# Sliding-window averages formed by small matrix products while projections are computed, instead of by adds on GpSimd between two stages

**Trace summary.** How to read it: one execution, slowest core, us unless ns; L and a number is a source line. 1 busy time by engine, 2 the same in 40 slices (tenths; PEclk the granted TensorE clock), 3 DMA queues, 4 the chain that set the end, 5 groups by cost and what they waited for, 6 DMA issues and landing times.

```text
span 2213.1 us, 34922 instructions
## 1 busy us (share of the span) xinstructions
PE 1997.6 (90%) x12264; PEld 1058.5 (48%) x12264; DVE 1108.6 (50%) x2245; ACT 537.1 (24%) x1006; POOL 290.9 (13%) x335
## 2 busy tenths in 40 slices
PE   6999968999999789999599999599999996999992
PEld 3555535666666533333155555256666664333330
DVE  2564647666666542323135564666666664333324
ACT  1111114344444211111111111244444441111110
POOL 0000006111111111212000000331111111111110
PEclk9999979999999989999899999699999997999996
DMA  6101040311121579999721210412121106999996
GB/s 243 48 38 47 38 149 33 115 58 57 58 75 48 192 292 388 385 401 397 291 94 70 85 57 29 162 61 92 59 75 57 57 29 254 360 399 398 382 364 268
DMA packets 90977, 370.89 MB, mean 168 GB/s; under 512 B 14320, under 2 KB 15472, under 8 KB 72432
## 3 DMA queue, kind: packets, MB, share of 16 engines
q1 hardware_dynamic: 72432, 314.49, 37.5%
q0 software_dynamic: 13824, 33.58, 3.9%
q10 hardware_dynamic: 4608, 21.37, 2.3%
HBM read 323.25 MB, written 62.91 MB: 174 GB/s over the span
## 4 chain that ended last, share of the span: by engine, by line
PE 69%; issue 12%; DVE 8%; DMA 7%; ACT 1%; POOL 1%; SPq 0%; DVEq 0%; POOLq 0%; ACTq 0%
PE PS L714 17%; PE PS L987 12%; PE PS L895 9%; PE PS L1003 6%; DMA work<-h_dram,work 6%; PE PS L821 4%; PE PS L724 3%; PE PS L843 2%; PE PS L856 2%; PE PS L824 2%; PE PB L834 2%; PE PA L834 1%; DVE work L1492 1%; PE PA L976 1%; DMA qreg<-y_dram 1%
## 5 line engine op out<-in xcount | busy, mean ns | idle before, releaser
L987 PE MATMUL PS<-wreg,work 128*32 128x512 f32 x1920 | 284.4, 596 | 0.0
L1289 DVE COPY work<-PB 128x512 f32<-128x512 f32 (+1 forms) x232 | 157.4, 678 | 249.2 <-PE PB L758 107.4
L714 PE MATMUL PS<-wreg 128*128 128x512 f32 (+2 forms) x640 | 237.9, 525 | 2.3 <-DVE wreg L1289 2.3
L895 PE MATMUL PS<-wreg,work 128*128 128x512 f32 x512 | 227.5, 598 | 0.7
L987 PE MATMUL PS<-qreg,work 128*32 128x512 f32 x1152 | 227.7, 597 | 0.0
L1492 DVE CUSTOM_DVE_ANT_0 work<-PS,wreg 128x1024 f32<-128x1024 f32 x128 | 152.6, 1220 | 97.4 <-PE PS L821 97.3
L1152 ACT ACTIVATE work<-work,mn 128x1024 f32<-128x1024 f32 x128 | 146.8, 1147 | 190.7 <-DVE mn L1492 189.2
L714 PE MATMUL PS<-wreg,work 128*128 128x512 f32 (+2 forms) x480 | 178.3, 524 | 0.0
L714 PEld LDWEIGHTS PS<-wreg 128*128 128x128 f32 x640 | 118.6, 190 | 103.2 <-issue 88.5
L987 PEld LDWEIGHTS PS<-wreg,work 128*32 128x32 f32 x1920 | 75.5, 110 | 173.8 <-issue 169.1
L1707 DVE TENSOR_TENSOR work<-work,PS 128x256 f32<-128x256 f32 x48 | 20.2, 422 | 269.7 <-ACT work L1222 269.7
(11 more groups left out here) (203 smaller groups left out, 2821.9 us busy)
## 6 DMA issues: line engine op xcount, KB each, us to landing
wreg<-in_w_gate SPq DMA_DIRECT2D x40, 1024.0 KB, 8.0
wreg<-in_w_up SPq DMA_DIRECT2D x40, 1024.0 KB, 11.3
wreg<-in_w_down SPq DMA_DIRECT2D x40, 1024.0 KB, 12.8
qreg<-in_w_gate SPq DMA_DIRECT2D x24, 1024.0 KB, 6.7
qreg<-in_w_up SPq DMA_DIRECT2D x24, 1024.0 KB, 9.0
qreg<-in_w_down SPq DMA_DIRECT2D x24, 1024.0 KB, 13.3
out<-work SPq DMA_DIRECT2D x32, 512.0 KB, 2.7
wreg<-in_alibi SPq DMA_DIRECT2D x16, 1024.0 KB, 5.5
```

The lines of the kernel that those rows point to most:

```text
L714: t = pe.matmul(PS[:, c * HALF:c * HALF + w], hT1[odd][:, k, :], win[:, k, c0:c0 + w], start=(k == 0), stop=(k == KD - 1))
L895: t = pe.matmul(OUT[half], catT[:, k, :], wo[:, k, half * HALF:(half + 1) * HALF], start=(k == 0), stop=(k == 5))
L987: m = pe.matmul(GU[rows, :].rearrange("p (m n) -> p m n", m=2), gT[r][:, k, rows], gate_up_of(home(expert_in(t, b), g))[:, :, k, :], start ...
L1289: t = dve.tensor_copy(dst, src)
```

**Starting point.**

- median of 3 runs: 2212.63 us (2211.37 to 2216.6)
- the profiled execution: 2214.87 us, span 2213.1 us
- TensorE busy: 1997.6 us, 90% of the span
- VectorE busy: 1108.6 us, 50%
- ScalarE busy: 537.1 us, 24%
- GpSimd busy: 290.9 us, 13%
- chain that ended last: TensorE 69%, issue 12%, VectorE 8%, DMA 7%, GpSimd 1%
- mean granted clock of TensorE: 0.957
- stage 1 of layer 0, 54 to 326 us: TensorE 253.75 of 272 us, VectorE 148.52
- head of stage 2 of layer 0, 328 to 385 us: TensorE 47.56 of 57 us, VectorE 39.89, GpSimd 39.96

**Computes.**

```python
for l in range(2):
    proj = rms_norm(x, g1[l]) @ w_in[l]                   # 1024 x 2144
    dq, dk, dv, cq, ckv, kr, pu = split(proj)             # pu: 1024 x 256
    o_diff = diff_attention(norm(dq), norm(dk), dv)       # 4 heads, two softmaxes each
    o_mla = mla_attention(norm(cq) @ w_uq, norm(ckv) @ w_ukv, rotate(kr))
    # the pooling mixer; group g has 64 channels and window w = WINDOWS[g]
    lo, hi = clip(t - w // 2, 0, 1023), clip(t + w // 2 - 1, 0, 1023)
    pooled[:, g] = (sum of pu[lo..hi, g]) / (hi - lo + 1) - pu[:, g]
    o_pool = (pooled[:, g] @ pool_w[l, g]) * pool_scale[l]
    x = x + concat(o_diff, o_mla, o_pool) @ w_out[l]
    x = x + top2_of_32_experts(rms_norm(x, g2[l]))
```

**Change tried.** The pooled values leave stage 1 ready. Before the first layer VectorE builds four band matrices `band` (128 tokens in, 144 tokens out, entries 1/w inside the window, less 1 on the diagonal) and, for the first and last 8 tokens of the sequence, `edges`, whose entries hold the shorter windows' shares. `turn_rest` then multiplies each group's 64 channels (as the stationary operand) with its band: a tile gives 144 columns, 8 beyond it on each side, and VectorE adds them to `put` instead of copying 128. The first and the last tile take two pieces per group, one of 8 columns. `put` is set to zero in stage 3 for the next layer. `pool_windows`, its buffers, the loads of `inv_count` and the semaphores `pooled` and `inv_loaded` are gone; the barrier between the stages stays, and so does the order of the work around it. On TensorE the first two tiles of stage 1's loop are written out ahead of it.

```diff
-            def turn_rest():
+            def pool_rows(first, last):
+                if first:
+                    return lambda g: ((PAD, edges[:, 0, g, :]), (2 * PAD, band[:, g, 2 * PAD:SPAN]))
+                if last:
+                    return lambda g: ((0, band[:, g, 0:P]), (P, edges[:, 1, g, :]))
+                return lambda g: ((0, band[:, g, :]),)
+
+            def turn_rest(first=False, last=False):
 
                 pe.wait_ge(s.tb_free, tb.next())
+                pieces = pool_rows(first, last)
                 for c in range(2):
-                    t = pe.transpose(PB[:, c * P:(c + 1) * P], pj[:, O_PU + c * P:O_PU + (c + 1) * P], ident)
+                    for part in range(len(pieces(0))):
+                        for h in range(2):
+                            at, weights = pieces(2 * c + h)[part]
+                            ch = O_PU + c * P + h * 64
+                            t = pe.matmul(PB[h * 64:(h + 1) * 64, c * SPAN + at:c * SPAN + at + weights.shape[1]],
+                                          pj[:, ch:ch + 64], weights, start=True, stop=True)
...
+                pe.wait_ge(s.band_ready, 1)
+                body(1, False, True)
+                body(0, False)
                 steady(pe)
-                with n.loop(pe, "p1", 0, NT // 2 - 1):
+                with n.loop(pe, "p1", 1, NT // 2 - 1):
...
-                keep(put[:, :, bass.ds(i * P + PAD, P)], PB[:, 0:2 * P].rearrange("p (c t) -> p c t", c=2))
+                here = put[:, :, bass.ds(i * P, SPAN)]
+                dve.wait_ge(s.tb_full, tb.next())
+                dve.tensor_tensor(here, PB[:, 0:2 * SPAN].rearrange("p (c t) -> p c t", c=2), here, ALU.add).then_inc(s.tb_free, 1)
+                mine.next()
...
+            def make_bands():
+                row, off = qreg[:, 0:SPAN], qreg[:, SPAN:2 * SPAN]
+                same, inside = qreg[:, 2 * SPAN:3 * SPAN], qreg[:, 3 * SPAN:4 * SPAN]
+                shares = flat(qreg, 4 * SPAN, (2, PAD))
+                steps = [0]
+
+                def made(ins):
+                    ins.then_inc(s.band_step, 1)
+                    steps[0] += 1
+                dve.wait_ge(s.band_loaded, 16)
+                made(dve.tensor_scalar(off, row, cst[:, K_P:K_P + 1], float(PAD), ALU.subtract, ALU.subtract))
+                dve.wait_ge(s.band_step, steps[0])
+                made(dve.tensor_scalar(same, off, 0.0, None, ALU.is_equal))
+                for g, w in enumerate(WINDOWS):
+                    dve.wait_ge(s.band_step, steps[0])
+                    made(dve.tensor_scalar(inside, off, float(w // 2), None, ALU.is_le))
+                    dve.wait_ge(s.band_step, steps[0])
+                    made(dve.scalar_tensor_tensor(inside, off, float(1 - w // 2), inside, ALU.is_ge, ALU.mult))
+                    made(dve.tensor_scalar(shares[:, 0, :], row[:, 0:PAD], float(w // 2), float(w), ALU.add, ALU.min))
+                    made(dve.tensor_scalar(shares[:, 1, :], row[:, 0:PAD], -1.0, float(PAD + w // 2), ALU.mult, ALU.add))
+                    dve.wait_ge(s.band_step, steps[0])
+                    made(dve.tensor_scalar(shares[:, 1, :], shares[:, 1, :], float(w), None, ALU.min))
+                    dve.wait_ge(s.band_step, steps[0])
+                    made(dve.reciprocal(shares, shares))
+                    made(dve.scalar_tensor_tensor(band[:, g, :], inside, 1.0 / w, same, ALU.mult, ALU.subtract))
+                    dve.wait_ge(s.band_step, steps[0])
+                    for k, at in enumerate((PAD, P)):
+                        made(dve.tensor_tensor(edges[:, k, g, :], inside[:, at:at + PAD], shares[:, k, :], ALU.mult))
+                        dve.wait_ge(s.band_step, steps[0])
+                        m = dve.tensor_tensor(edges[:, k, g, :], edges[:, k, g, :], same[:, at:at + PAD], ALU.subtract)
+                        if g < len(WINDOWS) - 1 or k == 0:
+                            made(m)
+                m.then_inc(s.band_ready, 1)
...
             dve.wait_ge(s.consts_loaded, 22)
+            make_bands()
             with dve.Fori(0, DEPTH) as layer:
...
-            def pool_windows():
-
-                lo, hi = slice(0, 64), slice(64, P)
-                add = lambda o, a, b: do(pool.tensor_tensor(o, a, b, ALU.add))
-                N = PAD + SEQ + PAD
-                add(pool_a[:, :, 1:N], put[:, :, 0:N - 1], put[:, :, 1:N])
-                add(pool_b[hi, 0, 2:N - 1], pool_a[hi, 0, 1:N - 2], pool_a[hi, 0, 3:N])
-                add(pool_b[:, 1, 2:N - 1], pool_a[:, 1, 1:N - 2], pool_a[:, 1, 3:N])
-                add(pool_a[:, 1, 4:N - 3], pool_b[:, 1, 2:N - 5], pool_b[:, 1, 6:N - 1])
-                add(pool_b[hi, 1, 8:N - 7], pool_a[hi, 1, 4:N - 11], pool_a[hi, 1, 12:N - 3])
-                pool.wait_ge(s.inv_loaded, inv.next(4))
-                for c in range(2):
-                    for part, buf in ((lo, pool_a), (hi, pool_b)):
-                        w, u = buf[part, c, PAD:PAD + SEQ], put[part, c, PAD:PAD + SEQ]
-                        do(pool.tensor_tensor(w, w, invc[part, c, :], ALU.mult))
-                        do(pool.tensor_tensor(u, w, u, ALU.subtract))
-                pool.sem_inc(s.pooled, 1)
...
                 def body(first, last):
-                    if first:
-                        pool_windows()
-                    else:
+                    if not first:
                         rsqrt(20, 1)
                     norm_diff()
...
                 gather(2, 0)
+                do(pool.memset(put[:, :, :], 0.0))
...
                 body(0, 0, True, False)
-                sp.wait_ge(s.pooled, pooled.next())
-                steady(sp)
                 load_expert(sp, layer, 0, 0, gu_loaded[0], dn_loaded[0])
...
             load_x_given(0)
+            sp.dma_start(qreg[:, 0:SPAN], slots_iota[:, 0:SPAN]).then_inc(s.band_loaded, 16)
```

More of the change, by code:

```diff
@@ L48 @@
 PAD = 8
+SPAN = PAD + 128 + PAD
 D_IN = 2144
@@ L167 @@
         'om': 8,
-        'pooled': 1,
         'mask': 1,
@@ L239 @@
  'pool': {'phase': 15,
-          'step': 93,
+          'step': 81,
           'var': 16,
           'odk': 8,
-          'inv': 4,
           'ids': 24,
@@ L365, in program @@
         put = sb("put", [P, 2, PAD + SEQ + PAD])
+        band = sb("band", [P, len(WINDOWS), SPAN])
+        edges = sb("edges", [P, 2, len(WINDOWS), PAD])
         tri = sb("tri", [P, P], BF16)
@@ L417, in program @@
         rope = L.take(4 * NT, ROPE).rearrange("p (a t) r -> p a t r", a=4)
-        pool_a, pool_b = flat(wreg, 0, (2, PAD + SEQ + PAD)), flat(wreg, 2 * 1040, (2, PAD + SEQ + PAD))
-        invc = flat(wreg, 4 * 1040, (2, SEQ))
         wo = flat(wreg, 6400, (KD, D))
@@ L505, in program @@
             "scores_ready", "biased", "max_ready", "exp_done", "mixed", "pv_done",
-            "od_kept", "od_ready", "om_ready", "pooled", "inv_loaded", "x_updated", "out_full", "hf_ready",
+            "od_kept", "od_ready", "om_ready", "band_loaded", "band_step", "band_ready", "x_updated", "out_full", "hf_ready",
             "iota_loaded", "wr_loaded", "wr_scaled", "logits_full", "logits_kept", "weights_loaded", "route_exp", "route_arg", "mask_ready", "rank_full", "nmax_ready",
@@ L686, in _ @@
             mixed, xup, odr, omr = n.on(s.mixed, "mixed"), n.on(s.x_updated, "xup"), n.on(s.od_ready, "od"), n.on(s.om_ready, "om")
-            pooled = n.on(s.pooled, "pooled")
             masks, oh, gth = n.on(s.mask_ready, "mask"), n.on(s.onehot_ready, "oh"), [
@@ L776, in phase1, with body @@
                 evacuated(tb)
-                def body(odd, last):
+                def body(odd, last, first=False):
                     project(0, odd)
@@ L781, in body @@
                     project(4, odd)
-                    turn_rest()
+                    turn_rest(first)
                     project(3, odd)
@@ L796, in phase1 @@
                 turn_maps()
-                turn_rest()
+                turn_rest(last=True)
                 up_q()
@@ L878, in turn_diff, with mix_pool @@
                 t.then_inc(s.ta_full, 1)
-            def mix_pool(i, first):
-                if first:
-                    pe.wait_ge(s.pooled, pooled.next())
+            def mix_pool(i):
                 pe.wait_ge(s.ta_free, ta.next())
@@ L921, in body @@
                             values_mla(u // 2 - 2, first, int(u == 7))
-                    mix_pool(i, first)
+                    mix_pool(i)
                     if first:
@@ L1760, in _ @@
             var, odk = n.on(s.var_ready, "var"), n.on(s.od_kept, "odk")
-            inv, idr = n.on(s.inv_loaded, "inv", 16), n.on(s.ids_ready, "ids")
+            idr = n.on(s.ids_ready, "ids")
             ya, yb = n.on(s.ya_ready, "ya"), n.on(s.yb_ready, "yb")
@@ L1889, in _ @@
             xst, hst = n.on(s.x_stored, "xst", 16, DONE), n.on(s.h_stored, "hst", 16, DONE)
-            pooled, guf, dn = n.on(s.pooled, "pooled"), n.on(s.gu_full, "guf"), n.on(s.down_full, "dn")
```

(4 more changed lines are left out.)

**Predicted.** TensorE or the work feeding it was taken as the bound in three places: 9 us for building bands plus 6.5 us for stage 1 products less 6 us in stage 2 gave 9.5 us more, 2222 us; range 2214 to 2230 us.

**Effect.** Run time went up by 0.54%.

The changed kernel takes 2227.18 us (median of 5 runs, 2224.83 to 2228.42) against 2216.4 us before (median of 5, 2211.37 to 2216.6, with the three runs known earlier). The ratio is 1.0054, with a 95% interval of 1.0043 to 1.0065: slower by 0.54%, 12 us. The profiled execution spans 2223.0 us, 9.9 us more than before. The granted clock is 0.957 in both.

The account below looks back on a forecast made before the run.

Parts of the forecast that it names:

- GpSimd's sums lay off the path, and cost only by slowing VectorE: Stage 2: nobody waits for GpSimd's sums, but VectorE is slower beside them, 2.69 us against 0.75 us for one instruction.
- this saves 3 us a layer: Stage 2, first tile's path: about five VectorE instructions no longer stretched, 3 us a layer, 6 us in all off.
- the bands cost 9 us on VectorE: Start, ahead of the first tile: 46 small instructions, nearly all waiting for the one before, taken as 9 us.
- all of it lies on the path: Start: the path to TensorE's first products goes through VectorE, so all 9 us of band building delay them.
- the band products cost 0.3 us a tile, taken as 0.4 in the sum: Stage 1, TensorE: eight products for two transposes, 0.3 us more a tile, 0.8 us without overlap; 6.5 us taken for sixteen tiles.
- the forecast's own bounds: Stage 1, sixteen tiles: band products cost 5 us with the overlap of alternating halves, up to 13 us without.
- the fast pace of these products comes from neighbours in different halves: Stage 1, TensorE: products with 64 stationary columns alternating between two halves overlap, 0.06 us each; without overlap double.

**Why the prediction was right, and which terms of it were mis-sized.**

The kernel became slower by 12 us (0.54%) because the pooled values' work moved from an engine that nobody waited for to TensorE, which has hardly a gap while it computes the projections. With the transposes put back in place of the band products the ratio to the kernel before fell from 1.0054 to 1.0004: 11 us, the main cause. Building the bands ahead of the first tile costs 5.5 us more, and the end of GpSimd's sums gives 5.3 us back. The forecast was 9.5 us slower, 2222 us; the measured 2227.18 us lies in its range of 2214 to 2230 us.

**That GpSimd's sums lay off the path, and cost only by slowing VectorE: right.** With the sums left out of the kernel before, it became 5.3 us faster (ratio 0.9976, 0.9965 to 0.9988), where 6 us were forecast. A scale of 1024 columns on VectorE took 2.69 us beside a sum and 0.75 us without, and an instruction with two inputs from SBUF 3.42 us and 1.28 us. The maximum over scores that VectorE reads from PSUM took 1.2 us in both. By the Trainium skill, page "SBUF — State Buffer", section "SBUF: two separate sides", VectorE and GpSimd share a pair of ports that one of them holds for a whole instruction, and VectorE wants it in its faster modes or with two inputs from SBUF; the rows agree: the 2.69 us instruction ended at 364.58 us, 0.55 us after the sum beside it (361.69 to 364.03 us), and the 3.42 us instruction at 347.60 us, 1.08 us after its sum (344.18 to 346.52 us).

**That this saves 3 us a layer: right in size, but one execution hid it.** The stretch is the first tile's attention, from the first score products to the first product of `mix_pool`. In the changed kernel's profile it was only 1.7 us shorter (50.9 us against 52.7 us), in ten such stretches without sums 2.7 us on average (47.9 to 50.9 us). VectorE was about 6 us shorter on the instructions that had run beside the sums, but only part of that was waited for: TensorE's idle time in the stretch fell from 9.7 to 7.3 us on average, while its busy time stayed (43.0 and 42.7 us). TensorE's clock moves the single execution. Around its waits at the head of the stage it ran at 0.50 of full speed, its lower level, and the moment at which it rose for good differed: 17 us after the first scores in the kernel before, and 19 us in the changed one, whose third group of score products took 3.79 us instead of 2.87 us. The shortest stretch, 47.9 us, had the highest mean clock, 0.92 against 0.84 in the changed kernel.

**That the bands cost 9 us on VectorE: right; that all of it lies on the path: wrong.** The 46 instructions took 9.0 us (7.87 to 16.85 us), 0.2 us each on average: 0.16 to 0.17 us for 8 columns and 0.23 to 0.31 us for 144. TensorE's first products came 5.25 us later in the profiled pair, and with the bands loaded from DRAM instead the kernel was 5.5 us faster, where 9 us were forecast. The step that failed is the path to the first product: it was followed through VectorE alone. ScalarE, next on it, had to issue eight loads of weights (4.59 us from 8.09 us) and to load a table (1.28 us from 13.01 us) before it could square the tile, though the tile stood ready at 10.69 us. That was 3.6 us of slack for VectorE in the kernel before, and 2.8 us in the run with the bands loaded.

**That the band products cost 0.3 us a tile, taken as 0.4 in the sum: too low.** They cost 0.56 us a tile (periods of 35.79 and 35.23 us), with the first and the last tile of a layer 5.2 us a layer, 10 us in all, where 6.5 us were taken; the forecast's own bounds were 5 and 13 us. The products themselves were nearly rightly priced: float32 products of 64 stationary columns, each a pair of instructions, start 0.12 us apart for 144 columns. What was left out are the borders of the group: 0.31 us instead of 0.22 us between the last instruction ahead and the first pair, 0.17 us from the first pair to the second and 0.22 us from the last pair to the transpose behind, where 0.12 us lie between two pairs, and 0.16 us instead of 0.11 us after that. The forecast took its price from 16 such products in a row in the attention of the kernel before (32 instructions in 1.97 us). They have the same borders inside (0.15 us to the second product, 0.20 us behind the last, 0.11 us between the others), but spread over 16 products and not over four. By the Trainium skill, page "TensorEngine Tiling (Array Packing)", section "Key Properties", a change of tiling mode drains the engine; the gaps of about 0.1 us at both ends fit this, but no run here separated them from the weight loads of the products. Fewer stationary columns alone don't make them: a transpose of 64 stationary columns between two of 128 starts 0.11 us behind the one ahead, and the next 0.11 us behind it, as the others do. That the fast pace of these products comes from neighbours in different halves, as the forecast had it, is refuted: with all products of one half first, the eight instructions took 0.65 us, 0.64 us alternating.

The sum came out near the measured time in part because two misses cancelled: 3.5 us too much at the start, and 3.5 to 4 us too little in the projections. Not settled is the last 1 us of the 12; it is within the interval (9.5 to 14.4 us). Why a group of these products costs more at its borders stays open too.

**What to carry to other kernels.**

Work that an idle engine does beside a busy one is priced by what it slows, not by its own length: 34 us of sums a layer cost under 3 us, and the half microsecond a tile that replaced them cost 5 us a layer on the engine without gaps. A delay ahead of the first tile counts only beyond the slack of every engine on the way to the first product, so follow the path through all of them before summing. And a short group of products of another shape is priced from start to start across its borders, not by the mean of a long group.

**What was not expected of the hardware.**

The two instructions of a float32 product with 64 stationary columns start together: in the changed kernel pairs start at 106.49, 106.66, 106.78 and 106.91 us, so that 144 columns cost 0.12 us a product. Products of 128 stationary and 128 moving columns took 2.05 us for 16 instructions, 0.26 us a product; 32 instructions with 64 stationary columns took 1.97 us, 0.12 us a product. The order of the halves had no part in it (0.65 against 0.64 us).

The length of the same stretch, from the first score products of stage 2 to the first product of `mix_pool`, varied from 47.9 to 50.9 us between executions of equal work there, with the moment at which TensorE's clock rose to its higher level (2.4 GHz).
